# S5 gate of five tiles moved to the second pass, w_up loaded by columns, all of w_down loaded behind the second pass

## What was changed

Tiles 12 to 16 leave the set of tiles whose S5 gate is computed in pass 1 and stored; it is computed in pass 2 as for tiles 0 to 2. w_up is loaded by eight blocks of 512 columns, each with a wait of its own in the first group of the MLP, and three of the loads are issued later. The quarter of w_down that was loaded in iteration 20 is loaded behind pass 2. The MLP's first two tiles go through w_down together, quarter by quarter. The Toeplitz copies go from ScalarE to GpSimd, the w_glu load from iteration 7 to 10, and the first three stores of hT behind the work of tile 0. In pass 2 some steps of the normalization trade places with those of S5.

```diff
-        TG = 3
+        TG, TL = 3, 12
+        def gated(T):
+            return TG <= T < TL
...
-        F_ORDER = (2, 0, 3, 1)
+        F_ORDER = (3, 2, 0, 1)
+        WUP_SEM = [(d_wup, 64)] * 4 + [(d_R0b, 48), (d_adaA, 32), (d_adaB[0], 80), (d_adaB[1], 64)]
+        def load_wup(e, c):
+            cast_load(e, wup[c], w_up, WUP_SEM[c][0], c * 512, c * 512 + 512)
...
-                gate_1(T, 0)
+                if gated(T):
+                    gate_1(T, 0)
...
-                if T < TG:
+                if not gated(T):
                     gate_s(T)
...
+            def down_pair():
+                e.wait_ge(p_ba, NT)
+                for n, c in enumerate(F_ORDER):
+                    e.wait_ge(d_wdn[c], 32 if c < 3 else 48)
+                    e.wait_ge(f_hid, 8 * c + 8)
+                    for T in range(2):
+                        if T == 1 and n == 0:
+                            e.wait_ge(n_hT, 2 * NT)
+                        for hf in range(2):
+                            for f in range(8 * c, 8 * c + 8):
+                                ins = e.matmul(bank(down_bank(T) + hf), lhsT=hid_of(0, T, f), rhs=wdn(f)[:, hf * 512:(hf + 1) * 512], start=n == 0 and f % 8 == 0, stop=n == 3 and f % 8 == 7)
+                        if n == 3:
+                            ins.then_inc(f_dn, 1)
+                    if n == 0:
+                        state_dec(1)
...
-                if T >= TG:
+                if gated(T):
                     ts_1(T, 1)
                     store_ts(T)
-                if T == 7:
-                    toep_1(0)
-                if T == 8:
-                    toep_1(3)
...
+            def toep_1():
+                e.wait_ge(d_toep, 128)
+                e.wait_ge(t_wst, 4)
+                for i in range(4):
+                    g = slice(8 * i, 8 * i + 8)
+                    e.tensor_copy(out=Toep[:, g, :].rearrange("p g (m l) -> p g m l", l=8), in_=Ttmp[:, g, :].rearrange("p g (l m) -> p g m l", l=8)).then_inc(t_Tp, 1)
...
-                if T == 7:
+                if T == 10:
                     e.wait_ge(d_kd, 64)
                     cast_load(e, wglu, w_glu, d_wglu)
...
-                if it == 20:
-                    e.wait_ge(p_gs, n_g2(TG))
-                    load_wdn(e, 2)
...
-                    load_wup(1)
-                if 25 <= it <= 29:
-                    load_wup(it - 23)
-                if it == 31:
-                    e.wait_ge(p_ssmg, 17)
-                    load_wup(7)
+                if it in (25, 26, 28, 30, 32, 33):
+                    load_wup(e, (25, 26, 28, 30, 32, 33).index(it) + 1)
+            e.wait_ge(p_ssmg, 17)
+            load_wup(e, 7)
             e.wait_ge(p_gr, 2 * NT)
             load_wdn(e, 3)
+            e.wait_ge(p_gs, 2 * NT)
+            load_wdn(e, 2)
             e.wait_ge(p_bs, 2 * NT)
             e.wait_ge(p_ms, 2 * NT)
             load_wdn(e, 0)
...
-                if TG <= T + 1 < NT:
+                if gated(T + 1):
                     load_ts(T + 1)
```

More of the change, by code:

```diff
@@ L357, in build_program @@
             AR.at(a)
-            wup.append(AR.alloc([4 * D], BF16))
+            wup.append(AR.alloc([8, 512], BF16))
         AR.at(R_A)
@@ L631, in n_g2 @@
         def n_g2(T):
-            return 2 * (NT - TG + T)
+            return 2 * (TL - TG + T) if T < TG else 2 * T
         def h2_at(T):
@@ L729, in vg_1 @@
                             e.wait_ge(r_vb, T)
-                            if T - 1 >= TG:
+                            if gated(T - 1):
                                 e.wait_ge(p_ts, n_g1(T - 1) + 1)
@@ L786, in retT_1 @@
                     e.wait_ge(r_uT, NT)
-                    e.wait_ge(p_ts, n_g1(NT))
+                    e.wait_ge(p_ts, n_g1(TL))
                 elif T + 2 < NT:
@@ L938, in out_S5d @@
                 e.wait_ge(e_Sp, 1)
-                e.wait_ge(p_ts, n_g1(PD + 4) + 1)
+                e.wait_ge(r_vb, PD + 5)
                 e.wait_ge(r_gs, PD + 5)
@@ L1012, in pe_program @@
                 if s_ended(T) is not None:
-                    e.wait_ge(p_ts, n_g1(T) + 1)
+                    if gated(T):
+                        e.wait_ge(p_ts, n_g1(T) + 1)
+                    else:
+                        e.wait_ge(r_vb, T + 1)
                     e.wait_ge(r_gs, T + 1)
@@ L1021, in pe_program @@
                     out_S5d()
-                gate_1(T, 1)
+                if gated(T):
+                    gate_1(T, 1)
             def gate_r(T):
@@ L1057, in gate_s @@
                     else:
-                        e.wait_ge(p_ts, n_g1(NT))
+                        e.wait_ge(r_vb, NT)
                         e.wait_ge(r_gs, NT)
@@ L1206, in up_F @@
                         e.wait_ge(p_ba, NT)
-                    if i == 0:
-                        e.wait_ge(d_wup, 128)
+                    if g == 0 and pos % 4 == 0:
+                        e.wait_ge(*WUP_SEM[pos // 4])
                     if g >= 1 and pos == 0:
@@ L1212, in up_F @@
                         for k in range(8):
-                            ins = e.matmul(bank(2 + i % 4), lhsT=wup[k][:, pos * 128:(pos + 1) * 128], rhs=hTq[:, :, k, :], start=k == 0, stop=k == 7)
+                            ins = e.matmul(bank(2 + i % 4), lhsT=wup[pos // 4][:, k, pos % 4 * 128:(pos % 4 + 1) * 128], rhs=hTq[:, :, k, :], start=k == 0, stop=k == 7)
                     else:
@@ L1217, in up_F @@
                             for k in range(8):
-                                ins = e.matmul(bank(2 + i % 4)[:, fi * 128:(fi + 1) * 128], lhsT=wup[k][:, f * 128:(f + 1) * 128], rhs=hTq[:, 0, k, :], start=k == 0, stop=k == 7)
+                                ins = e.matmul(bank(2 + i % 4)[:, fi * 128:(fi + 1) * 128], lhsT=wup[f // 4][:, k, f % 4 * 128:(f % 4 + 1) * 128], rhs=hTq[:, 0, k, :], start=k == 0, stop=k == 7)
                     ins.then_inc(f_up, 1)
@@ L1222, in down_F @@
                 T = GROUPS[g][j]
[L1223 to L1228, removed]
+                e.wait_ge(f_ga, T - 1)
                 b = down_bank(T)
@@ L1231, in down_F @@
                     for n, c in enumerate(F_ORDER):
-                        if T == 0 and hf == 0:
-                            e.wait_ge(d_wdn[c], 32 if c < 3 else 48)
                         if j == 0 and hf == 0:
@@ L1261, in pe_program @@
                     up_F(g, 0, up_banks(g))
+                if g == 0:
+                    state_dec(0)
+                    down_pair()
                 for j, T in enumerate(GROUPS[g]):
+                    if T < 2:
+                        continue
                     if T < 16:
@@ L1300, in hT_1 @@
                     e.wait_ge(d_hTs[T % 2], 16 * (T // 2))
-                if T - 2 >= TG:
+                if gated(T - 2):
                     e.wait_ge(p_gs, n_g1(T - 2) + 2)
@@ L1354, in ts_1 @@
                         e.wait_ge(d_tss, 16 * (T - TG))
-                    if T == 12:
-                        e.wait_ge(e_st, 4)
                 c = slice(hh * 512, hh * 512 + 512)
@@ L1418, in store_ret @@
                 e.dma_start(out=retd[T], in_=retT2[T % 2].rearrange("p a b -> p (a b)")).then_inc(d_rts[T % 2], 16)
[L1420 to L1424, removed]
             def K_act(gh):
@@ L1434, in act_program @@
             hT_1(0)
-            store_hT(0)
             hT_1(1)
-            store_hT(1)
             front_sq(2)
             hT_1(2)
-            store_hT(2)
             qkT_1(0)
@@ L1450, in act_program @@
             uT_1(0)
+            store_hT(0)
+            store_hT(1)
+            store_hT(2)
             qkT_1(1)
@@ L1478, in act_program @@
                 uT_1(T)
-                if T == 8:
-                    toep_1(1)
                 if T >= 2:
                     store_ret(T - 2)
-                if T >= TG:
+                if gated(T):
                     ts_1(T, 0)
-                if T == 8:
-                    toep_1(2)
                 if T >= 1 and T - 1 != PD:
@@ L2114, in dve_program @@
                     if u == 1 and m == 0:
-                        e.wait_ge(d_tss, 16 * (NT - TG))
+                        e.wait_ge(d_tss, 16 * (TL - TG))
                     gate_glu(n_glu(u, m), ssmU[u][:, m, :], ssmg[u % 2][:, m, :])
@@ L2120, in dve_program @@
                     scan_S5(s_begun(it - 1))
+                    if T >= 2:
+                        front_ms(NT + T - 2)
                 if T == 0:
@@ L2127, in dve_program @@
                 if T >= 2:
-                    front_ms(NT + T - 2)
+                    if s_begun(it - 1) is None:
+                        front_ms(NT + T - 2)
+                    else:
+                        front_xn(NT + T - 2)
                 if s_begun(it) is not None:
@@ L2132, in dve_program @@
                     unrot_S5(s_begun(it - 1))
-                if T >= 2:
+                elif T >= 2:
                     front_xn(NT + T - 2)
             battn_2(15)
+            battn_2(16)
             front_ms(NT + 15)
-            battn_2(16)
```

(28 more changed lines are left out.)

## What the kernel has to compute

```python
h = rms_norm(x, norm1_g) * (1 + sc1) + sh1
z = h @ w_in
q, k, v, g, u, gate_r, gate_s = split(z)
ret = rms_normalize(retention(rotary(q), rotary(k), v, r0)) * silu(g)
ssm = gelu(s5(u)); ssm = ssm * sigmoid(ssm @ w_glu)
merged = sigmoid(gate_r) * (ret @ w_br) + sigmoid(gate_s) * (ssm @ w_bs)
x = x + gt1 * (merged @ w_out)
h2 = rms_norm(x, norm2_g) * (1 + sc2) + sh2
x = x + gt2 * (square(relu(h2 @ w_up)) @ w_down)      # 1024 -> 4096 -> 1024
y = rms_norm(x, norm_f_g)
```

## The kernel as it stood

| what | us |
| --- | --- |
| median of the runs before | 1064.24 |
| the profiled execution's own time | 1066.25 |
| its span, slowest core | 1064.4 |
| TensorE busy | 971.2 |
| VectorE busy | 532.4 |
| ScalarE busy | 398.7 |
| GpSimd busy | 288.8 |

### Profiler output for the unedited kernel

One profiled execution on the slowest core, in us unless ns is written; L12 is line 12 of the kernel. 1 busy time (PEld: TensorE's weight loads), 2 busy tenths in 40 slices (PEclk: granted clock), 3 DMA queues, 4 the chain that ended last, 5 costly groups with the idle time before them and its releaser, 6 DMA issues.

```text
span 1064.4 us, 25644 instructions; the slowest of 8 cores (1048.6 to 1064.4 us)
## 1 busy us (share of the span) xinstructions
PE 971.2 (91%) x9251; PEld 604.4 (57%) x9316; DVE 532.4 (50%) x1018; ACT 398.7 (37%) x874; POOL 288.8 (27%) x276
## 2 busy tenths in 40 slices
PE   0278999999999899999889999999999999999996
PEld 0135767676767887788676444444444444444464
DVE  4764556766788588865555222332233223321332
ACT  1226775856665234444344530033102310232011
POOL 1775885545354144433324100000000000000000
PEclk9999999999999999999999999999999999999998
DMA  9997889969494978869998994310234014301320
GB/s 166 187 172 185 167 170 170 214 114 193 112 215 112 186 175 173 235 180 210 211 260 202 206 172 119 108 51 1 73 106 119 1 60 139 99 1 30 98 85 36
DMA packets 120250, 146.71 MB, mean 138 GB/s; under 512 B 53560, under 2 KB 74808, under 8 KB 120128
## 3 DMA queue, kind: packets, MB, share of 16 engines
q1 hardware_dynamic: 86592, 89.11, 29.8%
q0 software_dynamic: 26624, 45.62, 28.5%
q10 hardware_dynamic: 6912, 10.36, 2.8%
HBM read 148.46 MB, written 42.21 MB: 179 GB/s over the span
## 4 chain that ended last, share of the span: by engine, by line
PE 79%; DMA 12%; issue 3%; SPq 2%; ACT 1%; DVE 1%; POOL 0%; DVEq 0%; POOLq 0%; ACTq 0%
PE PS L1237 22%; PE PS L1213 21%; PE PS L739 5%; PE PS L720 5%; PE PS L1049 4%; PE PS L765 4%; PE PS L1093 4%; DMA arena<-w_in 3%; DMA x1d<-arena 3%; PE PS L751 2%; PE PS L1112 2%; DMA arena<-retd 2%; DMA arena<-k_mask 2%; PE PS L1135 2%; DMA arena<-cols 1%
## 5 line engine op out<-in xcount | busy, mean ns | idle before, releaser
L1237 PE MATMUL PS<-arena 128*128 128x512 bf16 x1062 | 234.8, 379 | 1.4
L1213 PE MATMUL PS<-arena 128*128 128x512 bf16 x1024 | 222.2, 379 | 1.5 <-DVE arena L2060 1.5
L1237 PEld LDWEIGHTS PS<-arena 128*128 128x128 bf16 x1088 | 105.8, 98 | 124.3
L1213 PEld LDWEIGHTS PS<-arena 128*128 128x128 bf16 x1024 | 100.0, 98 | 121.7 <-issue 1.6
L2481 POOL TENSOR_TENSOR arena<-arena 128x1 f32<-128x1 f32 x17 | 9.3, 549 | 454.7 <-DVE arena L2193 428.7
L1591 ACT ACTIVATE arena<-PS 128x512 bf16<-128x512 f32 x136 | 80.1, 597 | 139.8 <-PE PS L1213 123.8
L2157 DVE TENSOR_TENSOR arena<-arena 128x512 bf16<-128x512 bf16 x136 | 57.3, 425 | 147.0 <-ACT arena L1591 146.6
L1292 ACT ACTIVATE arena<-PS,arena 128x128 bf16<-128x128 bf16 x256 | 92.9, 471 | 45.4 <-PE PS L694 28.0
L1597 ACT ACTIVATE arena<-arena 128x1024 bf16<-128x1024 f32 x16 | 16.9, 1057 | 220.1 <-DVE arena L2189 220.1
L2186 DVE TENSOR_TENSOR arena<-PS,arena 128x1024 f32<-128x1024 f32 x16 | 19.6, 1224 | 128.0 <-PE PS L1237 120.9
L1049 PE MATMUL PS<-arena 128*128 128x128 bf16 x1088 | 64.5, 219 | 5.3 <-issue 4.9
(11 more groups left out here) (196 smaller groups left out, 1401.9 us busy)
## 6 DMA issues: line engine op xcount, KB each, us to landing
arena<-xin SPq DMA_DIRECT2D x34, 512.0 KB, 9.6
x1d<-arena SPq DMA_DIRECT2D x17, 512.0 KB, 8.5
arena<-x1d SPq DMA_DIRECT2D x17, 512.0 KB, 4.8
arena<-w_in POOLq DMA_DIRECT2D x4, 2048.0 KB, 40.4
arena<-w_ada POOLq DMA_DIRECT2D x8, 1024.0 KB, 15.8
arena<-w_up POOLq DMA_DIRECT2D x8, 1024.0 KB, 18.7
arena<-w_down POOLq DMA_DIRECT2D x4, 2048.0 KB, 34.0
yout<-arena SPq DMA_DIRECT2D x16, 512.0 KB, 3.0
```

The lines of the kernel that those rows point to most:

```text
L1213: ins = e.matmul(bank(2 + i % 4), lhsT=wup[k][:, pos * 128:(pos + 1) * 128], rhs=hTq[:, :, k, :], start=k == 0, stop=k == 7)
L1237: ins = e.matmul(bank(b + hf), lhsT=hid_of(g, j, f), rhs=wdn(f)[:, hf * 512:(hf + 1) * 512], start=n == 0 and f % 8 == 0, stop=n == 3 and ...
```

## Expected

The prediction took TensorE to bound the kernel (971.2 us busy of 1064.4). Its terms, -13 + 17.9 - 9 + 3 - 2 = -3 us, gave 1061 us, and one more for small DMA waits 1060 us, range 1049 to 1069 us.

## Timing with the edit

The kernel now needs 2.2% more time.

The changed kernel takes 1088.93 us (median of its runs, lowest 1085.69) against 1065.59 us for the kernel before in the same comparison. The ratio is 1.0216, 95% interval 1.0182 to 1.0251: slower by 23 us, and outside the predicted range.

The account below looks back on a forecast made before the run.

Parts of the forecast that it names:

- TensorE bounds the kernel, its matmuls stay, only idle time and clock can change: Whole kernel: TensorE is busy 971.2 of 1064.4 us and no matmul is removed, so only idle time and clock can change.
- Without the gate pass 1 saves 13 us, since VectorE becomes the limit: Pass 1, tiles 12 to 16: removing 17.9 us of gate matmuls saves only 13 us, VectorE working some 68 us, TensorE 67.
- Pass 2 gets 17.9 us and gives back 9: Pass 2: the gates add 17.9 us; fewer loads on saturated DMA engines and more TensorE work per tile give back 9 us.
- The five reloads and the added work per tile: Pass 2: five gate reloads leave and TensorE has more to do per tile, among the reasons for the 9 us back.
- 3 us of stall on the last quarters: Behind pass 2: 11 MB of w_up and w_down load from 555 to 657 us, last quarter needed near 656; 3 us stall.
- The Toeplitz copies on GpSimd and the later stores and load give 2 us: Toeplitz copies on GpSimd, later hT stores and later w_glu load: together a gain of 2 us.
- The strongest way to the other side: Eleven megabytes land late, the pair waits 15 us, pass 1 saves only 10: about 1076 us; slower by over 2% 0.03.

## Review

### Why the prediction was wrong

The forecast was 1060 us, 4 us less than before; the kernel became 23.3 us slower (1088.93 against 1065.59). No single step made the loss. Its largest part is that the S5 gates of tiles 12 to 16 were moved out of a pass where their time was mostly filler into a pass where they cost all of it. With the gates alone put back, the kernel took 12.6 us less than the changed kernel: the last five tiles of pass 2 fell from 81.7 to 63.9 us, 17.8 less, and the same tiles in pass 1 grew from 82.3 to 85.8, 3.5 more. With the Toeplitz copies (and the w_glu load) alone put back it took 9.2 us less, of which 6.1 lie in iterations 8 and 9. With the order of the w_down quarters alone put back it took 3.1 us less, and the stage concerned 5.6.

- **"TensorE bounds the kernel, its matmuls stay, only idle time and clock can change" held, and both changed for the worse.** TensorE's waits grew in every stage that the change touched but pass 2. The mean granted clock fell from 0.993 to 0.985 (median of the cores), which over 1080 us makes some 9 us; this is an estimate, it assumes that TensorE had work all the time, and it lies inside the stages below and not on top of them.
- **"Without the gate pass 1 saves 13 us, since VectorE becomes the limit" failed: this term was mis-sized.** Tiles 12 to 16 took 82.3 us against 84.5, 2.2 us saved, and 79.1 and 79.4 in two other kernels without the gates (the one with the Toeplitz copies put back, the one with the order put back), 5 us saved. Of the 17.9 us taken out, 9 came back as idle time of TensorE (1.8 us before, 10.9 after) and some 6 as a lower clock (0.93 over the 82 us instead of 1.00), for which the prediction had no term in this pass. The estimate compared sums of busy time, VectorE 68 us and TensorE 67 in 85 (VectorE was in fact busy for 64.7). The pace is set by two waits in a tile. TensorE waits for VectorE's masked scores before the retention's matmuls, 5.1 us in all in the five tiles of one core. And it waits for the finished retention before the w_glu matmul, which stands in front of the tile's v and g, 4.0 us in all on that core; behind that wait lie ScalarE's squares, VectorE, GpSimd's root and VectorE's product. One half of the gate stood just ahead of the first place, the other at the end of the iteration before the second. In tiles 14 and 16, without the gate, TensorE was busy 15.1 of 19.4 us and the granted clock was 0.91; tile 16 became 2.1 us longer than before (19.2 against 17.1) with 3.57 us less work in it. Nor was it VectorE's total: with VectorE instructions of 2.2 us per tile left out, only tiles 14 and 16 shortened, by 2.1 and 2.2 us, and the five together by 2.6. That the second wait costs its 4.0 us is read from the waits; no run took it away.
- **"Pass 2 gets 17.9 us and gives back 9" held in size, but not for the reasons given, so in part by luck.** Pass 2 gave back 11 us: 3.5 in its first twelve tiles and 7.7 in the last five (17.9 less 10.2). With the gates back in pass 1 the last five tiles took 63.9 us against 71.5 before, and the waits for a load, 2.1 to 5.8 us on each core before, were gone, with the DMA engines about as busy (0.92 against 0.95). So the busy share of the engines alone doesn't say what TensorE loses; it waited for one load, and that load came in time. The quarter of w_down had no share in it: loaded in iteration 20 again, it left these 63.9 us as they were. The five reloads and the added work per tile had none either, since that run had the reloads and not the work. What remains is the later w_up loads, their blocks of columns and the steps of the normalization that traded places; no run separates them.
- **"3 us of stall on the last quarters" held for the wait and missed what came with it.** The wait for w_down itself was 3.3 us (median of the cores), but the stretch from the first up-projection to the third tile's w_down grew by 6.3 us. The rest is 1.2 us of waiting for the squares of the last up-projection step and, on six of the eight cores, a fall of the granted clock (92.6 to 95.2 us for the stretch there, 89.7 and 90.4 on the two others). With the gates back in pass 1 and the quarter loaded in iteration 20 this stretch fell from 94.3 to 87.7 us. The prediction let the loads run from 555 us on; in fact the DMA engines were a third busy from 560 to 580 us, the last two w_up loads were issued at 589.7 us and w_down from 591.9 to 601.6, since each waits for space that pass 2 frees.
- **"The Toeplitz copies on GpSimd and the later stores and load give 2 us" had the wrong sign.** Beside the copies a VectorE instruction of the normalization took 9.1 us instead of 1.1, on every core. Iterations 8 and 9 took 6.4 us more; with the copies on ScalarE they were back to within 0.3 us. The later hT stores brought nothing that shows: up to iteration 8 the kernel took 182.4 us against 181.4 before.
- **The order of the quarters was in the diff and not in the sum: a term put at nothing.** It begins each tile with the quarter whose inputs the last up-projection step fills, so TensorE waits 1.2 to 1.4 us in each of four groups. With the old order for all but the first two tiles, the rest of the MLP took 390.9 us instead of 396.5, and these waits were gone.

By stage: the gates 14.3 us (17.8 less 3.5), iterations 8 and 9 6.4, the late quarter 6.6, the order 5.6, and 7.6 the other way in the last five tiles of pass 2. That makes 25.3, where the measured loss is 23.3. The agreement is partly chance: with the 79 us that tiles 12 to 16 took in those two other kernels the gates come to 11 us and the sum to 22; and the 3.5 us that the first twelve tiles of pass 2 gained, in which those kernels differ by 2 us too, are not in it. The strongest way to the other side that was named, late w_down and a poor gain in pass 1 with 1076 us, had two of the four causes and half of the loss. The spread of tiles 12 to 16 without the gates goes with the clock in part: where they took 79.1 and 79.4 us the granted clock over them was 0.96 (medians of the cores), where they took 82.3 it was 0.93, which makes some 2 of the 3 us. Why it falls more often in one execution than in another is left open.

### What to carry to other kernels

Work taken from a pipelined stage is won only where the engine has no gap: look at each tile for the wait that the work was covering, and at the chain through all engines, not at sums of busy time; and count what the new gaps can cost in clock. When loads or accumulation are reordered, ask for every consumer which producer comes last; an order that suits the first group can cost a wait in every later one. Before moving copies from ScalarE to GpSimd, look at what VectorE does in that window.

### What was unexpected of the hardware

- Four GpSimd copies of 128x1024 bf16 in SBUF (7.93 us in all) beside a VectorE tensor_scalar (128x1024, f32 to bf16) made the latter last 9.10 us instead of 1.11; the same copies on ScalarE took 2.04 to 2.09 us each and did not. The Trainium skill, "SBUF — State Buffer", section "SBUF: two separate sides", calls the port pair that VectorE and GpSimd share "an exclusive lock, not a bandwidth split", kept for a whole instruction by the one that starts first, where VectorE's instruction needs that pair. The traces agree in that the VectorE instruction ends only after the last copy. The first copy is recorded 0.6 us behind the start of VectorE's instruction, but GpSimd was already at work: it had begun to issue a load 0.2 us ahead of it, and the copies follow that issue without a gap, on all eight cores. So VectorE's instruction, once it waited, ended behind five GpSimd instructions in a row. The load's issue alone also shows: beside it the VectorE instruction takes 1.11 us, and on core 1 of the kernel with the copies on ScalarE, where it started 1.0 us after the issue had ended, 0.75.
- Idle gaps of 2 us in a tile went with a granted clock of 0.91 over that tile (tiles 14 and 16), where on core 0 of the kernel before the same tiles ran at 1.00 with the gates in them; in tile 16 the work left out was 3.57 us and TensorE's busy time fell by 1.7 (16.86 to 15.15). The 0.91 is a mean of two levels. In tile 14 on core 1 the granted clock was 1.00 (2.4 GHz) until TensorE had waited 2.06 us for the finished retention, and just behind that wait 0.50 (1.2 GHz):

```profile
295.64:302.20 6.56, 4.50 (x30) 2.23 (x28) 5.13 (x13) 3.94 (x15) 3.24 (x3) 1.00 0.86 143
...
301.76 1.44 PE L966 MATMUL PS<-arena 128*128 128x512 bf16 x4 [2.06 <-DVE arena L1881]
...
302.30:305.50 3.20, 3.20 (x9) 1.03 (x8) 3.20 (x6) 2.38 (x4) 0.65 (x2) 0.50 1.08 175
```
